# Three local reorderings in a long two-block kernel: low halves of activations, gate sigmoids, output gates

### Which function is being tuned?

```python
def dilated_mixer(h, w_in, w_out):            # "first mixer"
    proj = (h @ w_in).reshape(B, S, N_GROUPS, 3, N_HEADS, HEAD_DIM)
    ...
    o = jnp.einsum('gbsh,gbshd->bshd', wts, jnp.stack(outs, axis=0))
    return o.reshape(B, S, ATTN_WIDTH).astype(h.dtype) @ w_out

def rglru_mixer(h, w_in, conv_w, conv_b, w_a, b_a, w_x, b_x, lam, w_out):   # "recurrent layer", 1536 wide
    u = h @ w_in
    xb, gate = u[..., :D_RNN], u[..., D_RNN:]
    xb = causal_depthwise_conv(xb, conv_w, conv_b)
    xblk = xb.reshape(bsz, s, N_GATE_BLOCKS, BLOCK_W)
    r = jax.nn.sigmoid(jnp.einsum('bsnc,ncd->bsnd', xblk, w_a).reshape(bsz, s, D_RNN) + b_a)
    i = jax.nn.sigmoid(jnp.einsum('bsnc,ncd->bsnd', xblk, w_x).reshape(bsz, s, D_RNN) + b_x)
    log_a = -C_RG * r.astype(jnp.float32) * jax.nn.softplus(-lam.astype(jnp.float32))
    a = jnp.exp(log_a)
    bt = jnp.sqrt(-jnp.expm1(2.0 * log_a)) * (i * xb).astype(jnp.float32)
    _, hseq = lax.associative_scan(_lin_rec_combine, (a, bt), axis=1)
    y = hseq.astype(h.dtype) * jax.nn.silu(gate)
    return y @ w_out
```

### Which lines change?

In the first mixer's last body VectorE's split ahead of the low halves of the merged heads is skipped at step 22 and comes at step 23, behind those low halves. In the recurrent layer ScalarE takes the first two sigmoids of group 0, and the last tap of tile 8, ahead of the split of unit 16; it splits units 19 and 20 together ahead of all six sigmoids of group 1, and VectorE splits unit 20 ahead of the first scan. The multiplication of the output gate by its sigmoid goes from GpSimd (four instructions a group) to VectorE (one a group, at the head of `outputs`).

```diff
--- before.py
+++ after.py
@@ -1586,9 +1586,9 @@
                 for o in range(4):
                     split(u + 4 * j + 9 + o)
                     conv_high(4 * j + o)
+            gate_sigmoids(0, 0, 2)
+            last_tap(8)
             split(u + 17)
-            last_tap(8)
-            gate_sigmoids(0, 0, 2)
             last_tap(9)
             gate_sigmoids(0, 2, 3)
             last_tap(10)
@@ -1604,10 +1604,8 @@
             decay_squares(0)
             split(u + 19)
             energy_root(0)
-            split(u + 20)
-            gate_sigmoids(1, 0, 3)
             split(u + 21)
-            gate_sigmoids(1, 3, 6)
+            gate_sigmoids(1)
             split(u + 22)
             out_sigmoids(0)
             split(u + 24)
@@ -1889,14 +1887,6 @@
                     so_far = L_SG[:, 0, :] if k == 1 else L_X[:, 1, :]
                     nc.gpsimd.tensor_tensor(L_X[:, 1, :], so_far, L_SG[:, k % 4, :], ALU.add).then_inc(sq_sum, 1)
 
-            def out_gates(j):
-
-                for o in range(4):
-                    pool.wait_ge(lsg_ready, 4 * j + o + 1)
-                    nc.gpsimd.tensor_tensor(L_G[:, o, :], L_G[:, o, :], L_SG[:, o, :], ALU.mult).then_inc(lgs_ready, 1)
-
-            for j in range(3):
-                out_gates(j)
             for h in range(RH):
                 for j in range(4):
                     pair, i = divmod(j, 2)
@@ -2120,7 +2110,8 @@
             for m in range(6):
                 u = U["A"] + 12 * m
                 for i in range(24):
-                    split(u + i // 2 + 4)
+                    if (m, i) != (5, 22):
+                        split(u + i // 2 + 4)
                     if m == 0 and i == 9:
                         variance(0, T_BANK, T + 12)
                         rstd(0, T + 12)
@@ -2450,6 +2441,8 @@
             def outputs(j):
 
                 tiles = slice(4 * j, 4 * j + 4)
+                dve.wait_ge(lsg_ready, 4 * j + 4)
+                tt(L_G[:, :, :], L_G[:, :, :], L_SG[:, :, :], ALU.mult).then_inc(lgs_ready, 4)
                 dve.wait_ge(h_done, 4 * j + 4)
                 dve.wait_ge(lgs_ready, 4 * j + 4)
                 tt(L_W[:, tiles, :], L_H[:, tiles, :], L_G[:, :, :], ALU.mult).then_inc(y_done, 1)
@@ -2478,6 +2471,7 @@
             energy(0)
             split(u + 20)
             out_inputs(0)
+            split(u + 21)
             recur(0)
             split(u + 22)
             gated_inputs(1)
```

### What did one profiled run look like?

The page is one execution under the profiler, slowest core; times in us unless marked ns, Lnnn a source line. Parts: engine busy times, 40 slices in busy tenths (PEclk is TensorE's granted clock), DMA queues, the critical chain, the costliest instruction groups (busy, mean ns, idle before and its releaser), DMA issues.

```text
span 2216.3 us, 27109 instructions
## 1 busy us (share of the span) xinstructions
PE 2189.3 (99%) x10590; PEld 1770.6 (80%) x10590; DVE 1192.3 (54%) x2045; ACT 829.4 (37%) x1410; POOL 465.4 (21%) x320
## 2 busy tenths in 40 slices
PE   8999999999999999999999999999999999999998
PEld 7788887887888888877777888888877887877877
DVE  4665556665744443355456544423788965443343
ACT  4334323435332232234433323222469463324322
POOL 2542233341511010133335101002303101110100
PEclk9999999999999999999999999999999999999999
DMA  4222223221233332332222233333233332322222
GB/s 152 86 69 81 79 77 120 82 76 58 86 96 98 101 95 95 95 115 77 83 80 76 95 95 96 101 99 95 95 96 105 95 105 76 95 80 76 92 76 86
DMA packets 87901, 201.49 MB, mean 91 GB/s; under 512 B 7736, under 2 KB 46904, under 8 KB 87776
## 3 DMA queue, kind: packets, MB, share of 16 engines
q1 hardware_dynamic: 83184, 189.62, 27.0%
q10 hardware_dynamic: 4592, 10.13, 1.4%
HBM read 197.54 MB, written 2.18 MB: 90 GB/s over the span
## 4 chain that ended last, share of the span: by engine, by line
PE 91%; DVE 3%; ACT 2%; POOL 1%; issue 1%; DMA 1%; SPq 0%; DVEq 0%; ACTq 0%; POOLq 0%
PE PS L582 50%; PE PS L628 6%; PE PS L630 6%; PE PS L629 6%; PE PS L653 2%; PE PS L655 2%; PE PS L654 2%; PE PS L1200 2%; PE PS L724 1%; PE PS L710 1%; PE PS L700 1%; PE PS L969 1%; PE PS L948 1%; PE PS L958 1%; DVE WL L1922 1%
## 5 line engine op out<-in xcount | busy, mean ns | idle before, releaser
L1922 DVE TENSOR_TENSOR WL<-WR,WH 128x1024 fp32r<-128x1024 f32 x353 | 468.6, 1334 | 715.1 <-ACT WH L1248 714.6
L1248 ACT ACTIVATE WH<-WR 128x1024 fp32r<-128x1024 f32 x353 | 369.9, 1056 | 648.9 <-DMA WR<-in_ws 633.0
L582 PE MATMUL PS<-XH,WH 128*128 128x512 f32 x1024 | 401.7, 392 | 1.9 <-DVE WL L1922 1.9
L582 PE MATMUL PS<-XL,WH 128*128 128x512 f32 x1024 | 398.5, 389 | 0.0
L582 PE MATMUL PS<-XH,WL 128*128 128x512 f32 x1024 | 398.5, 389 | 0.0
L628 PE MATMUL PS<-XH,WH 128*128 128x512 f32 x544 | 223.6, 411 | 4.5 <-DVE XL L2149 3.8
L582 PEld LDWEIGHTS PS<-XH,WH 128*128 128x128 f32 x1024 | 192.2, 188 | 44.9 <-issue 4.8
L582 PEld LDWEIGHTS PS<-XL,WH 128*128 128x128 f32 x1024 | 192.2, 188 | 40.6 <-issue 1.4
L582 PEld LDWEIGHTS PS<-XH,WL 128*128 128x128 f32 x1024 | 192.2, 188 | 40.2
L630 PE MATMUL PS<-XH,WL 128*128 128x512 f32 x544 | 215.0, 395 | 0.0
L629 PE MATMUL PS<-XL,WH 128*128 128x512 f32 x544 | 214.2, 394 | 0.0
(11 more groups left out here) (364 smaller groups left out, 3750.1 us busy)
## 6 DMA issues: line engine op xcount, KB each, us to landing
WR<-in_ws SPq DMA_DIRECT2D x281, 512.0 KB, 3.5
WR<-in_ws SPq DMA_DIRECT2D x144, 256.0 KB, 3.3
B_CB<-gates ACTq DMA_DIRECT2D x8, 512.0 KB, 3.9
A_WB<-weight_rows_out ACTq DMA_DIRECT2D x24, 128.0 KB, 3.2
XTOK<-in_x SPq DMA_DIRECT2D x4, 512.0 KB, 5.5
out<-OUT SPq DMA_DIRECT2D x8, 256.0 KB, 2.0
R_D<-in_decay ACTq DMA_DIRECT2D x4, 256.0 KB, 2.6
GAIN<-in_post ACTq DMA_DIRECT2D x1, 512.0 KB, 4.3
```

The lines of the kernel that those rows point to most:

```text
L582: mm = pe.matmul(PS[:, bank + o, :], l, r, start=first and kk == 0 and i == 0, stop=last and kk == 1 and i == 2)
L1248: nc.scalar.activation(WH[:, s, :], WR[:, s, :], ACT.Copy).then_inc(hi_ready, 1)
L1922: tt(WL[:, s, :], WR[:, s, :], WH[:, s, :].bitcast(F32), ALU.subtract).then_inc(lo_ready, 1)
```

### What were the times without the change?

| what | value |
|---|---|
| median of three runs | 2220.03 us (2219.35 to 2220.38) |
| the profiled execution, its own time | 2218.14 us |
| its span in the trace | 2216.3 us |
| TensorE matmul busy | 2189.3 us (99%) |
| VectorE, ScalarE, GpSimd busy | 1192.3, 829.4, 465.4 us |

### Did it help?

The changed kernel takes 2212.13 us (median of six runs, 2211.25 to 2213.10) where the kernel before took 2220.20 us in the same sessions (2219.35 to 2220.94).

A forecast was written before the change was run, and what follows sets the result against it. The prediction took TensorE, busy 99% of the span, to bound the kernel, so only shortening its waits counts. It summed 3.6 + 0.8 = 4.4 us and forecast 2215.5 us, with a range of 2213.8 to 2217.6 us.

The forecast's parts named there:

- The mixer's term: At the mixer's end, low halves moved ahead of a split give back about 3.6 us of TensorE's 3.8 us wait.
- the first low half: At the mixer's end, VectorE's first low half can be done near 513.5 in place of 517.0.
- ScalarE's pace: At the mixer's end, the pace of ScalarE's high halves keeps the other low halves ahead of TensorE.
- the late split: At the mixer's end, VectorE's split whose unit is not needed yet; nothing behind depends on it coming late.
- The recurrent term: In the recurrent layer, what is left of the shortened waits after new waits and delays: 0.8 us.
- the first sigmoids' wait: In the recurrent layer, the sigmoids of group 0 lose their wait of 2.2 us; about 1.1 us gets through.
- the low half of unit 19: In the recurrent layer, still done at 1658.1 by VectorE's unchanged chain, so about 1.1 us of 2.2 us gets through.
- the wait for unit 20: In the recurrent layer, TensorE's wait of 1.9 us for this unit goes.
- group 2's sigmoids: In the recurrent layer, only about 1.1 us earlier on dense ScalarE; TensorE waits some 2.7 us instead of 0.8 us.
- 0.2 us lost to group 3: In the recurrent layer, VectorE's added output gates may cost the start of group 3 0.2 to 0.3 us.
- The waits for such halves: TensorE's waits for low weight halves, 2.7 us listed; the forecast has the wait of 1.9 us for unit 20 go.
- VectorE's other work would be quicker without GpSimd beside it: In the recurrent layer, with output gates off GpSimd, VectorE's other work there should be quicker; no size given.

### Why was the prediction wrong?

The main cause of the fall of 8.1 us is that TensorE no longer stands idle for 3.8 us at the first mixer's end, in front of the low halves. With that reordering alone the kernel was 5.1 us faster (3.1 to 7.1), and its trace shows 3.6 us of wait and 1.5 us of clock gone. The recurrent layer's reorderings alone gave 2.7 us (0.4 to 4.7). The forecast was 4.4 us in all, 3.6 us for the mixer and 0.8 us for the recurrent layer (its time, 2215.5 us, is 0.1 us lower than that sum gives); it had the direction, and two of its terms were too small.

- **The mixer's term, 3.6 us, was mis-sized: 5.1 us in the trace and in the runs.** That the first low half would be done near 513.5 us, that ScalarE's pace would keep the others ahead, and that nothing depends on the late split was right: TensorE restarted at 513.49, and the wait gave 3.7 us. What the term left out is the clock. After the idle stretch the granted clock had fallen from 1.00 to 0.50 for 3.4 us, and the products there started 0.43 us apart instead of 0.23; the rows of the trace before, behind the wait, showed this (durations of 0.63 us where others have 0.39), but only the wait was read. When 14 useless products filled the wait and nothing else came sooner, the clock stayed up in the traced execution and TensorE gained 1.4 us behind the wait. That execution was the fastest of ten; their median fell by 0.7 us, with an interval that holds 1.5 us as well as no change, so the size of the clock's part rests on the traces.
- **The recurrent term, 0.8 us, was mis-sized: 2.1 us in the trace of the change.** Its steps were nearly all as forecast: the first sigmoids' wait gone (+2.1), most of a microsecond lost again to the low half of unit 19 (-0.8), the wait for unit 20 gone (+1.9), a wait of 2.55 us for group 2's sigmoids where 0.8 us stood (-1.8), 0.2 us lost to group 3. Together that is 1.1 us: TensorE's lead over the kernel before grows there from 5.1 to 6.2 us.
- **The step that is missing in it** is the second, shorter wait for a low weight half. The waits for such halves were priced at 1.9 us out of a total of 2.7 us, and the other 0.84 us were taken as staying. They stood in the output product at 1750 us, behind GpSimd's third output gate of 9.3 us, and went when the gate moved to VectorE: 1.0 us. With the output gates alone moved, the trace shows 0.9 us won at that very product.
- **That VectorE's other work would be quicker without GpSimd beside it** was right: three scans took 3.45 us instead of 6.54 us. It was taken as a help to VectorE only, and not followed to where VectorE was late for TensorE.
- **What stays open:** the spans of the profiled executions differ by 7.2 us and the medians by 8.1 us. The interval of the ratio (5 to 11 us) holds both, and single executions scatter: the profiled one before took 2.1 us less than the median of its kernel, the one after 0.9 us less. With the output gates alone moved, one trace had another half-clock stretch, behind a wait of 2.58 us for the first sigmoid of group 0; the change takes that wait away, so more such stretches may have gone in other executions. That is argued only, and the change brings a wait of 2.55 us in front of group 2.

### What carries over to other kernels?

A stall of TensorE can cost more than its length: look at the granted clock and at the durations of the products behind it, and price both. A trace is one execution: hold it against the median of the runs before a microsecond is read from it. When a wait for one releaser is listed with a total and a longest, find every one of its places before deciding which the change removes. An instruction moved off a slow engine is worth what the queue that waited for it does next: here the gain was not in the gate but in the weight splits behind it.

### What did the runs show of the hardware?

- Behind an idle stretch of 3.8 us the granted clock fell to 0.5 (1.2 GHz) for 3.4 us in all three traces that had one. Shorter stretches were not alike: each of the six traces has one wait of 2.2 to 2.6 us for the recurrent layer's sigmoids, and the clock fell behind one of them (2.58 us) and not behind the other five (the longest 2.55 us).
- In all six traces the clock also fell to 0.5 for 3.4 or 6.8 us between 43 and 52 us, and TensorE had not waited since 10 us. There it runs 24 products of one column, which take 4.5 us; the profile counts it as busy, and the mean granted clock from 45 to 50 us was 0.50 in the kernel before and 0.75 in the kernel after.
- VectorE was slowed by GpSimd's products of two tiles beside it: three scans took 6.54 us while GpSimd multiplied, and 3.45 us without it. The Trainium skill, page "SBUF — State Buffer", section "SBUF: two separate sides", says that a VectorE operation with two inputs in SBUF and a GpSimd operation that reads SBUF take turns at one shared pair of ports, each for a whole instruction. The scans, which read two tiles in SBUF, agree with that.
